# Expert loop of a decoder block: one-hots made before the down product's eviction, and the gate-up bias as two groups of 32 rows

**Profile.** The page is one execution under the profiler, slowest core; times in us unless marked ns, Lnnn a source line. Parts: engine busy times, 40 slices in busy tenths (PEclk is TensorE's granted clock), DMA queues, the critical chain, the costliest instruction groups (busy, mean ns, idle before and its releaser), DMA issues.

```text
span 1267.9 us, 16011 instructions
## 1 busy us (share of the span) xinstructions
PE 1183.3 (93%) x6019; PEld 553.9 (44%) x6019; DVE 435.2 (34%) x822; ACT 213.6 (17%) x343; POOL 22.5 (2%) x42
## 2 busy tenths in 40 slices
PE   4999999999999989999999999999989999999997
PEld 2777889985333333333333333333333333333332
DVE  3327756573222323232322222232323222323223
ACT  4246644441010110000000000010100000000001
POOL 0000120001000000000000000000000000000000
PEclk9999999999999999999999999999999899999999
DMA  9987755688999999999999999899999999999991
GB/s 333 369 308 268 253 211 181 218 339 353 359 420 418 418 418 418 418 418 418 418 417 417 418 417 417 359 398 418 418 418 418 418 418 417 417 418 418 417 416 61
DMA packets 101606, 471.37 MB, mean 372 GB/s; under 512 B 8825, under 2 KB 10186, under 8 KB 66730
## 3 DMA queue, kind: packets, MB, share of 16 engines
q1 hardware_dynamic: 98696, 468.31, 92.3%
q10 hardware_dynamic: 2882, 2.67, 0.7%
HBM read 469.89 MB, written 1.06 MB: 371 GB/s over the span
## 4 chain that ended last, share of the span: by engine, by line
PE 89%; DVE 3%; ACT 2%; issue 2%; DMA 2%; SPq 1%; DVEq 0%; POOL 0%; POOLq 0%; ACTq 0%
PE ps L909 36%; PE ps L945 18%; PE ps L698 15%; PE ps L881 5%; PE ps L854 5%; PE ps L836 4%; ACT r_work L1146 2%; PE ps L929 2%; DMA stage<-in_w_in 1%; PE ps L614 1%; SPq L443 1%; DVE r_work L1490 1%; PE ps L897 1%; DVE r_work L1556 1%; DMA r_conv<-in_consts 0%
## 5 line engine op out<-in xcount | busy, mean ns | idle before, releaser
L909 PE MATMUL ps<-expert,r_work 128*64 128x512 f32 x2048 | 464.5, 613 | 0.8 <-DVE r_work L1504 0.8
L909 PEld LDWEIGHTS ps<-expert,r_work 128*64 128x64 f32 x2048 | 149.7, 141 | 302.0 <-issue 302.0
L945 PE MATMUL ps<-expert,r_work 128*64 128x512 f32 x1024 | 226.8, 595 | 11.5 <-ACT r_work L1146 11.5
L1569 DVE TENSOR_SCALAR r_v<-ps 128x512 f32<-128x512 f32 x32 | 22.1, 692 | 408.1 <-PE ps L909 408.1
L1142 ACT ACTIVATE r_v<-r_v 128x512 f32<-128x512 f32 x32 | 20.1, 630 | 741.1 <-DVE r_v L1569 741.1
L945 PEld LDWEIGHTS ps<-expert,r_work 128*64 128x64 f32 x1024 | 77.6, 137 | 140.1 <-issue 131.9
L698 PE MATMUL ps<-x_hi,w_hi 128*128 128x256 f32 x352 | 103.1, 293 | 7.8 <-DVE x_lo L1239 7.8
L1588 DVE TENSOR_TENSOR r_work<-ps,r_gb 64x512 f32<-64x512 f32 x64 | 44.1, 689 | 188.3 <-PE ps L945 187.9
L1245 DVE TENSOR_TENSOR w_lo<-stage,w_hi 128x2048 fp32r<-128x2048 f32 x36 | 82.4, 2290 | 71.5 <-ACT w_hi L1007 71.5
L698 PE MATMUL ps<-x_lo,w_hi 128*128 128x256 f32 x352 | 101.0, 287 | 0.0
L698 PE MATMUL ps<-x_hi,w_lo 128*128 128x256 f32 x352 | 100.8, 286 | 0.0
(11 more groups left out here) (210 smaller groups left out, 872.1 us busy)
## 6 DMA issues: line engine op xcount, KB each, us to landing
expert<-in_w_gate_up SPq DMA_DIRECT2D x256, 1024.0 KB, 15.5
expert<-in_w_down SPq DMA_DIRECT2D x128, 1024.0 KB, 10.0
stage<-in_w_in SPq DMA_DIRECT2D x26, 1024.0 KB, 5.3
stage<-in_w_ada SPq DMA_DIRECT2D x16, 1024.0 KB, 6.9
ada_first<-in_w_ada SPq DMA_DIRECT2D x16, 512.0 KB, 11.9
stage<-in_w_o_attn SPq DMA_DIRECT2D x4, 1024.0 KB, 5.7
stage<-in_w_merge SPq DMA_DIRECT2D x4, 1024.0 KB, 5.6
stage<-in_w_out_conv SPq DMA_DIRECT2D x2, 1024.0 KB, 6.0
```

Of the source, the lines that this page charges most:

```text
L909: mm = pe.matmul(ps[CAP * g:CAP * g + CAP, j, :], xg[:, 2 * (k % 4) + k // 4, :], buf[:, col:col + 512], start=False, stop=(k == KD - 1))
L945: mm = pe.matmul(ps[CAP * half:CAP * half + CAP, 6, :], aT[:, ch, CAP * g:CAP * g + CAP], expert[n][:, 1024 * (q % 2) + 512 * half:1024 * ...
```

**Starting point.**

| what | value |
|---|---|
| device time, median of 3 | 1273.35 us |
| the profiled execution: span | 1267.9 us |
| TensorE busy, mean granted clock | 1183.3 us (93%), 0.976 |
| VectorE busy | 435.2 us (34%) |
| DMA: moved, mean rate | 471.37 MB, 372 GB/s |
| chain of waits: TensorE, VectorE, DMA | 89%, 3%, 2% |
| L836, gate-up bias, one expert | 8 records, 1.88 to 1.94 us |
| L1588, eviction of the down product, mean | 689 ns, two for an expert |

**Reference program.**

```python
def expert_block(args):
    tok, wts, e = args
    xb = hf[tok]
    gu = jnp.dot(xb, w_gate_up[e]) + b_gate_up[e]          # (rows, 2048)
    glu = jnp.minimum(gu[:, ::2], SWIGLU_LIMIT)
    lin = jnp.clip(gu[:, 1::2], -SWIGLU_LIMIT, SWIGLU_LIMIT)
    act = glu * jax.nn.sigmoid(SWIGLU_ALPHA * glu) * (lin + 1.0)
    y = jnp.dot(act, w_down[e]) + b_down[e]
    return y.astype(jnp.float32) * wts[:, None]
```

**Modification.** Two things change in the loop. VectorE's one-hots for an expert (`gather_hot`, `select`, `wp`, and the step of `posm`) move from the head of that expert to a function `ready`, called for the next expert between `tokens_in` and the eviction of the down product. And the bias of gate-up, 32 rows of 2048 in a 128-row tile with zeros below, becomes two groups of 32 rows with 1024 columns each, with a one-hot of 64 rows that holds the expert's row in either group; each bias matmul reads 32 rows. The zeroing of the bias tile is gone, and its load, now three loads, no longer waits for it.

```diff
-                for j in range(2):
-                    for g in range(2):
-                        col = 1024 * g + 512 * j
-                        pe.matmul(ps[CAP * g:CAP * g + CAP, j, :], sel, bgu[:, col:col + 512],
+                for g in range(2):
+                    for j in range(2):
+                        rows_of = slice(32 * j, 32 * j + 32)
+                        pe.matmul(ps[CAP * g:CAP * g + CAP, j, :], sel[rows_of], bgu[rows_of, g, :],
                                   start=True, stop=False)
...
-                    act.wait_ge(kv_dead, 1)
-                    act.dma_start(bgu[0:E, :], b_gate_up[0]).then_inc(late_landed, 16)
+                    act.wait_ge(scores_done, H)
+                    for j in range(2):
+                        src = b_gate_up[0].rearrange("e (g j n) -> e j g n", g=2, j=2)[:, j]
+                        act.dma_start(bgu[32 * j:32 * j + 32], src).then_inc(late_landed, 16)
+                    act.dma_start(quad, consts[0:64, C_QUAD:C_QUAD + 32]).then_inc(late_landed, 16)
...
-                src = ident[:, bass.ds(e, 1)] if not isinstance(e, int) else ident[:, e:e + 1]
-                v.tensor_copy(sel, src.broadcast_to([P, CAP])).then_inc(sel_ready, 1)
+                src = quad[:, bass.ds(e, 1)] if not isinstance(e, int) else quad[:, e:e + 1]
+                v.tensor_copy(sel, src.broadcast_to([64, CAP])).then_inc(sel_ready, 1)
...
+            def ready(m, p, last):
+                i = 2 * m + p
+                e, e_next = (2 * m + p) % E, (2 * m + p + 1) % E
+                if not (last and p == 1):
+                    v.wait_ge(gather_done, i + 1)
+                    gather_hot(e_next)
+                    select(e_next)
+                if p == 0:
+                    v.wait_ge(st_ready, m + 1)
+                for t in range(T):
+                    ins = v.tensor_scalar(wp[:, t, CAP * p:CAP * p + CAP], iota, posm[:, t, bass.ds(e, 1)],
+                                          comb[:, t, bass.ds(e, 1)], ALU.is_equal, ALU.mult)
+                ins.then_inc(wp_ready, 1)
+                v.wait_ge(wp_ready, i + 1)
+                own.done(v.tensor_scalar(posm[:, :, bass.ds(e, 1)], posm[:, :, bass.ds(e, 1)], float(-CAP), None,
+                                         ALU.add))
+
+            ready(0, 0, False)
...
             def pair(m, last):
                 for p in range(2):
                     i = 2 * m + p
-                    e, e_next = (2 * m + p) % E, (2 * m + p + 1) % E
-                    if not (last and p == 1):
-                        v.wait_ge(gather_done, i + 1)
-                        gather_hot(e_next)
-                        select(e_next)
-                    if p == 0:
-                        v.wait_ge(st_ready, m + 1)
-                    for t in range(T):
-                        ins = v.tensor_scalar(wp[:, t, CAP * p:CAP * p + CAP], iota, posm[:, t, bass.ds(e, 1)],
-                                              comb[:, t, bass.ds(e, 1)], ALU.is_equal, ALU.mult)
-                    ins.then_inc(wp_ready, 1)
...
-                    v.wait_ge(wp_ready, i + 1)
-                    own.done(v.tensor_scalar(posm[:, :, bass.ds(e, 1)], posm[:, :, bass.ds(e, 1)], float(-CAP), None,
-                                             ALU.add))
...
                     if not (last and p == 1):
                         v.wait_ge(gather_done, i + 2)
                         tokens_in()
+                        ready(m + 1 if p else m, 1 - p, last)
 
                     v.wait_ge(down_used, 4 * i + 4)
```

More of the change, by code:

```diff
@@ L65 @@
 M_SH1, M_SC1, M_SH2, M_SC2 = 0, 8, 24, 32
-C_ID, C_TRI, C_ONE, C_IOTA, C_THR, C_PAIR, C_FLIP = 0, 128, 256, 384, 448, 452, 454
-NCONST = 454 + 128
+C_ID, C_TRI, C_ONE, C_IOTA, C_THR, C_PAIR, C_FLIP, C_QUAD = 0, 128, 256, 384, 448, 452, 454, 582
+NCONST = 454
+NDRAM = 582 + 32
 NSMALL = 1300
@@ L180, in block_kernel @@
         r_cu = sb("r_cu", 1544)
-        cst = sb("cst", NCONST - 128)
+        cst = sb("cst", NCONST)
         small = sb("small", NSMALL)
@@ L216, in block_kernel @@
         kT = r_k[:, :].rearrange("p (k n) -> p k n", k=H)
-        bgu = r_k[:, :]
+        bgu = r_k[0:64, 0:1024].rearrange("p (g n) -> p g n", g=2)
+        quad = r_k[0:64, 1024:1056]
         x1T = r_v[:, :].rearrange("p (k n) -> p k n", k=KD)
@@ L252, in block_kernel @@
         g_hot = r_work[:, 2048:2176].rearrange("p (t n) -> p t n", t=T)
-        sel = r_work[:, 2176:2240]
+        sel = r_work[0:64, 2176:2240]
         aT = r_work[:, 2240:2752].rearrange("p (c n) -> p c n", c=4)
@@ L346, in block_kernel @@
         last_rows = sem("last_rows")
-        zeroed, kv_dead = sem("zeroed"), sem("kv_dead")
+        zeroed = sem("zeroed")
         gathered, gathered_read = sem("gathered"), sem("gathered_read")
@@ L566, in _ @@
                 root(ors, oss, VD).then_inc(r_o_ready, 1)
-            pool.wait_ge(scores_done, H)
-            pool.wait_ge(o_turned, H)
-            nc.gpsimd.memset(bgu, 0.0).then_inc(kv_dead, 1)
             pool.wait_ge(pT_ready, H)
@@ L573, in _ @@
             nc.gpsimd.memset(y2, 0.0).then_inc(zeroed, 1)
+            pool.wait_ge(o_turned, H)
             nc.gpsimd.memset(st, 0.0).then_inc(zeroed, 1)
@@ L832, in gate_up_bias @@
                 pe.wait_ge(sel_ready, i + 1)
-                for j in range(2):
-                    for g in range(2):
-                        col = 1024 * g + 512 * j
-                        pe.matmul(ps[CAP * g:CAP * g + CAP, j, :], sel, bgu[:, col:col + 512],
+                for g in range(2):
+                    for j in range(2):
+                        rows_of = slice(32 * j, 32 * j + 32)
+                        pe.matmul(ps[CAP * g:CAP * g + CAP, j, :], sel[rows_of], bgu[rows_of, g, :],
                                   start=True, stop=False)
-            pe.wait_ge(late_landed, 32)
+            pe.wait_ge(late_landed, 64)
             gate_up_bias(0)
@@ L1428, in _ @@
                 if n == BDOWN_SCALED:
-                    v.wait_ge(late_landed, 32)
+                    v.wait_ge(late_landed, 64)
                     v.wait_ge(gates_ready, 2)
@@ L1624, in constants @@
 def constants():
-    cst = np.zeros((P, NCONST), np.float32)
+    cst = np.zeros((P, NDRAM), np.float32)
     cst[:, C_ID:C_ID + P] = np.eye(P)
@@ L1634, in constants @@
     cst[:, C_FLIP:C_FLIP + P] = np.eye(P)[::-1]
+    cst[np.arange(P), C_QUAD + np.arange(P) % 32] = 1.0
     dist = np.maximum(S - 1 - np.arange(384), 0)
```

**Outcome.** The edit saved 1.0% of the run time.

| | before | after |
|---|---|---|
| device time, median of 18 runs each | 1271.09 us (1254.06 to 1279.51) | 1252.78 us (1249.78 to 1256.58) |
| the profiled execution: span | 1267.9 us | 1251.4 us |
| TensorE: busy, mean granted clock | 1183.3 us, 0.976 | 1161.3 us, 0.982 |
| DMA: moved, mean rate | 471.37 MB, 372 GB/s | 471.38 MB, 377 GB/s |
| gate-up bias of one expert | 1.88 to 1.94 us | 1.09 us |

The medians differ by 18.3 us (1.4%), the spans of the two profiled executions by 16.5 us. The ratio is 0.990 with a 95% interval of 0.9874 to 0.9925, a gain of about 13 us; it takes from each kernel only runs within 1.5% of that kernel's fastest, and since the times of before scatter over 25 us, its six slowest runs are not in it.

What follows compares the result with a forecast made beforehand. Weight loads, 60.1 us a pair, were to bound the changed kernel: last load near 1232, plus 4.5 and 11.5 us, gives span 1248, 20 us less, of which 18 were kept. Predicted time 1255.5 us, range 1248 to 1266.

Steps and rivals of the forecast that it cites:

- TensorE set the pace before the change, but barely: Loop: TensorE takes 59.6 us a pair of experts; the pair's weights take 60.1 us at 419 GB/s, met from buffers filled ahead.
- The pause of 2.60 us before the transpose goes, and with it slow clock of 1.2 us a pair: Loop, before the scatter-weight transpose: one-hots finish during the down product, saving 2.6 and 1.2 us a pair, 57 us over 15.
- The bias saves half of 1.9 us if its groups overlap: Gate-up bias matmuls, 1.9 us an expert: overlapping groups of rows may save half.
- Most of it is lost to waits for loads: Loop: TensorE could do a pair in 54 to 56 us, but weights come every 60.1 us, so it waits.
- The end is the last load plus 4.5 us plus a tail of 11.5 us: Kernel end: last load near 1232, down product ends about 4.5 us later, span ends 11.5 us after that.
- the whole 6 us that the loads lost for lack of buffers: Loads around 800 us, down to 231 GB/s: two low slices worth 6 us; buffers freed sooner bring the last load forward.
- the sum: Whole span: last load near 1232, about 4.5 us and 11.5 us give 1248, 20 us less.
- The other side: Loop and last expert: load waits drop TensorE's clock, roughly 20 us of products double, near 1280 us; chance of slower 0.04.
- 2 us more were held back: Whole kernel: of the 20 us gain in span, 18 were kept, for a stream of loads not perfectly packed.

**Why the prediction was right.**

The main cause: the change took more from TensorE than the loads of the expert weights could follow. With the bytes of the loads halved (one run of each kernel), TensorE ran a pair of experts in 54.32 us after the change, against 59.92 us before it, 84 us over the loop, and the whole kernel took 1189.60 us against 1277.46. With full loads a pair's weights, 25.17 MB at 418 GB/s, take 60.2 us, and only 18.3 us of the gain stay (1271.09 to 1252.78 us). What stays is the lead that the loads had built up: before the change the last load landed 18.0 us ahead of the end of the last down product, now 6.0 us; and the stream itself ends 4.5 us earlier, since buffers come free sooner: from 800 to 810 us, where the loads lack them, 338 GB/s instead of 227.

Step by step:

- *TensorE set the pace before the change, but barely.* Right. Halving the loads of the kernel before left it within its own scatter (1277.46 us, its runs 1263.9 to 1277.61), and it waited for no load.
- *The pause of 2.60 us before the transpose goes, and with it slow clock of 1.2 us a pair.* Right. VectorE has its one-hots done 4.4 us before the down product ends (below). Of 16 gate-up products after the pause, 12 had taken 15.06 to 16.75 us instead of 13.95. With the order changed alone (one-hots made earlier, bias as before), a pair that waited for no load took 55.55 us, against a mean of 59.53 before: 4.0 us, forecast 3.8.
- *The bias saves half of 1.9 us if its groups overlap.* Nearly: 1.09 us, a saving of 0.8 us an expert. A record of the group lasts about as long as before (613 ns in the median, 592 before), and its eight records end in 1.09 us instead of 1.89, so more of them run side by side: the time fits four matmuls at once, on two groups of rows and two of columns, where two ran. The Trainium skill, "TensorEngine Tiling (Array Packing)", section "Key Properties", says that tiles of the array work independently and in parallel; this trace agrees, with 1.09 us where the same number of columns took 1.89.
- *Most of it is lost to waits for loads.* Right, and the strongest finding: with the order changed alone the kernel took 1253.28 us, with the bias changed alone 1255.13 us, with both 1252.78 us. Each part by itself reaches the limit, the bias only just; together they add little but waits. The full change waits 43.4 us for gate-up loads, the order alone 31.3 us, the bias alone 3.8 us while it keeps the whole pause (40.9 us). In every full stretch of 70 us or more, before and after, the stream of weights ran at 417 to 419 GB/s. The Trainium skill, "DMA: Bandwidth & Descriptors", section "Where 436 GB/s comes from", names two ceilings, 435 GB/s for the fabric and about 358 for one core's transfers from HBM, and says that the second binds such loads; the 418 measured here on loads from HBM is above the second, so the measurement decides, and it agrees with the first.
- *The end is the last load plus 4.5 us plus a tail of 11.5 us.* The mechanism was right, two terms were mis-sized. The last load landed at 1233.9, not 1232: the forecast had the whole 6 us that the loads lost for lack of buffers come back, and only about two thirds of it did. Before the change they lost 4.6 us from 800 to 810 us (227 GB/s of 418) and 1.7 us from 830 to 900 us (408); after it, 1.9 us (338 GB/s) and 0.2 us (417). The loop's first gate-up began 1.95 us later in the execution after (306.77, 304.82 before), but this did not delay the stream: from 300 to 350 us it moved 347 GB/s, and 344 before. And TensorE ended 6.0 us behind it, not 4.5, because the last gate-up load, not the last down load, sets the end: from its share of the product at 1225.99 it is 1.94 + 3.63 us, then the turning of the activations and 7.1 us of down product until 1239.9. The tail was 11.5 us, as forecast. The span came to 1251.4 where the sum had 1248.
- *The other side: load waits drop the clock and stretch the last expert.* It half happened, and was hidden. Of six waits of 3.07 to 4.12 us, five were followed by slow products, as in these lines of TensorE's timeline after the change:

```profile
769.93 10.47 PE L909 MATMUL ps<-expert,r_work 128*64 128x512 f32 x48
784.52 5.35 PE L909 MATMUL ps<-expert,r_work 128*64 128x512 f32 x16 [4.12 <-DMA expert<-in_w_gate_up]
```

Sixteen records at the rate of the first line would take 3.5 us; they took 5.35. In that stretch TensorE was waiting 3 us or more for loads in each pair anyway, which probably hid the loss; no run tried it. In the last experts the waits were 0.5 us each and the granted clock was 1.00.

That the time came so near to the forecast (1252.78 us, forecast 1255.5) is in part luck, as errors cancelled. The span came out 3.4 us above the sum (1251.4 against 1248, a gain of 16.5 us instead of 20). On the other side the profiled execution's span lay 5.5 us below the median of before, and this was carried along as if it belonged to every run, and 2 us more were held back. Each run's time is only about 2 us above its own span (1.8 to 2.1); the rest was the scatter of the kernel before. That scatter follows the clock: beside one another, runs of before had spans of 1261.8, 1271.0 and 1275.5 us at granted clocks of 0.982, 0.974 and 0.969. The changed kernel's 18 runs, held by the loads, stay within 6.8 us. The fastest run of before, 1254.06 us, was not traced, but an estimate from the traced one fits it: its three pairs without a slow product took 58.21 to 58.22 us, so 15 such pairs take 873.2 us where it took 892.9, and its span of 1267.9 us would fall to about 1248, if no load held it up. The loads held the changed kernel at 1251.4. By this estimate the kernel before comes near the floor of the loads by itself when its clock seldom drops; the changed kernel was there in all 18 runs.

The order in which VectorE now works, in its timeline after the change: `tokens_in` ends, the one-hots (L1493, L1448, L1555) follow at once, and the eviction (L1595) waits 4.38 us for the down product.

```profile
824.76 0.53 DVE L1493 TENSOR_SCALAR r_work<-cst,small 128x64 f32<-128x64 f32 x2
825.20 0.18 DVE L1448 COPY r_work<-r_k 64x64 f32 x1
825.39 0.54 DVE L1555 TENSOR_SCALAR r_work<-cst,small 128x64 f32<-128x64 f32 x2
825.96 0.17 DVE L1559 TENSOR_SCALAR small<-small  x1
830.51 1.39 DVE L1595 TENSOR_TENSOR r_work<-ps,r_gb 64x512 f32<-64x512 f32 x2 [4.38 <-PE ps L945]
```

**What to carry to other kernels.**

When a compute engine is 93% busy and the chain of waits names hardly anything else (89% here), divide the bytes of a loop's period by the rate of the transfers before adding up what an edit saves: here 60.2 us of loads stood beside 59.5 us of products, and the buffers filled ahead had hidden that the loads were already the slower of the two. Below that floor an edit buys only the lead that is left at the end of the loop, and two edits that save on the same engine do not add: either one alone gave the whole gain (1253.28 and 1255.13 us alone, 1252.78 us both). Halving the bytes of the loads while the products stay is a cheap way to see what the compute side really gained, and which side to work on next.

**What the runs showed of the hardware.**

- A pause of 2.60 us was enough to bring TensorE's granted clock down, but not each time: of 15 such pauses 12 were followed by a slow gate-up product in the profiled execution of before, 10 with the bias changed alone, and all 15 in the kernel before with halved loads; with the pause gone, no product behind the transpose took more than 14.16 us. At worst 2.80 us were lost (16.75 instead of 13.95 us). A time limited by TensorE scattered with it: spans of 1261.8 to 1275.5 us at granted clocks of 0.983 to 0.969, and 25 us over 18 runs, against 6.8 us for the changed kernel, which the loads hold. Part of such a stretch runs at the lower of the two levels, 1.2 GHz, as this window of before shows (its clock, 0.50, is the third number from the end), though TensorE was busy all through it; the pause had ended at 810.78 us.

```profile
812.40:815.40 3.00, 3.00 (x10) 0.76 (x8) 0.00 (x0) 0.00 (x0) 0.00 (x0) 0.50 1.05 425
```

- In small pieces the same waiting did not lower the clock here. From 900 to 1150 us the changed kernel waits for loads in 28 pieces of at most 0.6 us, and the granted clock is 1.00; up to 800 us it waited in six single pieces of 3.07 to 4.12 us, five of them followed by slow products. With the order changed alone, pieces of 3.10, 3.58 and 3.60 us were followed by slow products, and pieces of 2.75 and 2.79 us were not. What differs in the program is the order of the loads, which changes after the eighth pair: from there the rest of the next expert is loaded ahead of the first part of the one after it. That this order is what splits the waits was not tried by itself.
